# Another order of the norms between FFN and projections, and gate and path products set between the products of projection pieces

### What does this kernel compute?

```python
def modulated(x, i):
    return rmsnorm(x, w['norm_pre'][i]) * (1 + mod[:, 3 * i + 1, None]) + mod[:, 3 * i, None]

def residual(x, out, i, weight):
    return x + weight * mod[:, 3 * i + 2, None] * rmsnorm(out, w['norm_post'][i])

x = residual(x, swiglu(modulated(x, 0), w['ffn_w1'][0], w['ffn_w3'][0], w['ffn_w2'][0]), 0, 0.5)
mix, ctx_tensors = mixer_fn(modulated(x, 1))
x = residual(x, mix, 1, 1.0)
...
# in the mixer: nine projections by w_in, and the GLA's log gates
z = lr.astype(f32) @ w_up[d].astype(f32) + b_up[d].astype(f32)
return (jax.nn.log_sigmoid(z) / GLA_TAU).reshape(B, L, GLA_HEADS, GLA_DK)
```

### What was edited?

In the norms, chunks 2 and 3 are gated as chunks 0 and 1 are: ScalarE scales each block by its gate (`weigh`), VectorE multiplies halves by the reciprocal root (`divide`) and adds them (`add_half`); VectorE's block-wise `gate_blocks` and the whole `add` are gone. The first half of chunk 1's addition moves behind the last evacuation of the down products. The means of `pre1` for chunks 2 and 3 stand earlier among the tile products: four products (12 matmuls) and eight products (24 matmuls).

In the pieces, `gates` becomes `gate(n)`: seven are set one by one between the products of the second span of piece 0, five between those of the first span of piece 1. `paths` becomes `path_totals`, which stays behind piece 6, and `path(t)`, set between the products of piece 7, the last one behind them. ScalarE's and VectorE's work on the gates is put in another order, and the low part of the last log-gate block moves from GpSimd to VectorE.

```diff
-    mean_after = {(0, 1, 7): (pre1, 1), (1, 0, 7): (post, 2), (1, 1, 7): (post, 3), (3, 0, 6): (pre1, 2), (5, 0, 2): (pre1, 3)}
+    mean_after = {(0, 1, 7): (pre1, 1), (1, 0, 7): (post, 2), (1, 1, 7): (post, 3), (3, 0, 2): (pre1, 2), (4, 1, 2): (pre1, 3)}
...
-            def piece(p, middle=lambda: None):
+            def piece(p, between=lambda c, kk: None):
                 s, bank = pw.slot(p), 4 + p % 2
                 pw.ready(pe, p)
                 bank_read(pe, p)
...
                         for kk in range(KB):
                             mm = product3(pe, banks[:, bank, at:at + n], pw.hi[s][:, kk], pw.lo[s][:, kk],
                                           k.h_hi[:, c, kk, 0:n], k.h_lo[:, c, kk, 0:n], kk == 0, kk == KB - 1)
-                        if c == 0:
-                            middle()
+                            if kk < KB - 1:
+                                between(c, kk)
                 else:
                     pe.wait_ge(own_ready, 2)
                     for kk in range(KB):
                         mm = product_pair(pe, banks[:, bank], pw.hi[s][:, kk], pw.lo[s][:, kk], pair(own_h[:, kk]), kk == 0, kk == KB - 1)
+                        if kk < KB - 1:
+                            between(0, kk)
                 mm.then_inc(p_ready, 1)
...
-            def gates():
-
-                pe.wait_ge(lr_done, NSP)
-                pe.wait_ge(gate_in, 16 * 2)
-                pe.wait_ge(gkv_out, TILES)
-                for t in range(TILES):
-                    mm = pe.matmul(banks[:, t // 2, t % 2 * 256:t % 2 * 256 + 256], mx.lr[:, t * P:(t + 1) * P], mx.w_up[:, 0],
-                                   start=True, stop=True)
-                    if t % 2:
-                        mm.then_inc(z_ready, 1)
-                for dr in range(2):
-                    for t in range(2):
-                        mm = pe.matmul(banks[:, 6 + dr, t * 256:t * 256 + 256], mx.lr_own[:, t * P:(t + 1) * P], mx.w_up[:, 1 + dr],
-                                       start=True, stop=True)
+            def gate(n):
+
+                if n == 0:
+                    pe.wait_ge(lr_done, NSP)
+                    pe.wait_ge(gate_in, 16 * 2)
+                    pe.wait_ge(gkv_out, TILES)
+                if n < TILES:
+                    x, w_of = mx.lr[:, n * P:(n + 1) * P], mx.w_up[:, 0]
+                else:
+                    dr, t = divmod(n - TILES, 2)
+                    x, w_of = mx.lr_own[:, t * P:(t + 1) * P], mx.w_up[:, 1 + dr]
+                mm = pe.matmul(gate_bank(n // 2)[:, n % 2 * 256:n % 2 * 256 + 256], x, w_of, start=True, stop=True)
+                if n % 2:
                     mm.then_inc(z_ready, 1)
 
+            def gates_in_first(c, kk):
+                if c:
+                    gate(kk)
+
+            def gates_in_second(c, kk):
+                if c == 0 and kk < 2 * GATES - KB + 1:
+                    gate(KB - 1 + kk)
+
             def totals():
 
                 pe.wait_ge(c_ready, 3)
-                pe.wait_ge(la_split, Z_FAR)
+                pe.wait_ge(la_split, Z_FAR - 1)
+                pe.wait_ge(la_split_vector, 1)
                 for t in range(TILES):
                     pe.matmul(banks[0:2 * TILES, 0, 0:256], tot_r[:, t], la_hi[:, t], start=t == 0, stop=False)
                     mm = pe.matmul(banks[0:2 * TILES, 0, 0:256], tot_r[:, t], la_lo[:, t], start=False, stop=t == TILES - 1)
                 mm.then_inc(t_ready, 1)
 
-            def paths():
+            def path_totals():
 
                 pe.wait_ge(t_out, 1)
                 pe.wait_ge(norm_c_in, 16 * 3)
...
                 for a in range(2):
                     mm = pe.matmul(banks[:, 7, 2 * a:2 * a + 2], mx.t_sb[:, a * P:(a + 1) * P], mx.way_of[:], start=True, stop=True)
                 mm.then_inc(tot_ready, 1)
-                for t in range(TILES):
-                    out = banks[:, t // 2, t % 2 * 256:t % 2 * 256 + 256]
-                    pe.matmul(out, path_r[:, t], la_hi[:, t], start=True, stop=False)
-                    pe.matmul(out, path_r[:, t], la_lo[:, t], start=False, stop=False)
-                    if t == 0:
-                        pe.wait_ge(t_split, 1)
-                    pe.matmul(out, sel_r[:, t], t_hi[:], start=False, stop=False)
-                    mm = pe.matmul(out, sel_r[:, t], t_lo[:], start=False, stop=True)
-                    if t % 2:
-                        mm.then_inc(e_ready, 1)
+
+            def path(t):
+                out = banks[:, t // 2, t % 2 * 256:t % 2 * 256 + 256]
+                pe.matmul(out, path_r[:, t], la_hi[:, t], start=True, stop=False)
+                pe.matmul(out, path_r[:, t], la_lo[:, t], start=False, stop=False)
+                if t == 0:
+                    pe.wait_ge(t_split, 1)
+                pe.matmul(out, sel_r[:, t], t_hi[:], start=False, stop=False)
+                mm = pe.matmul(out, sel_r[:, t], t_lo[:], start=False, stop=True)
+                if t % 2:
+                    mm.then_inc(e_ready, 1)
...
                 if p == 0:
-                    piece(p, gates)
+                    piece(p, gates_in_first)
+                elif p == 1:
+                    piece(p, gates_in_second)
+                elif p == TOTALS + 2:
+                    piece(p, lambda c, kk: path(kk))
+                    path(TILES - 1)
                 else:
                     piece(p)
...
             act.wait_ge(down_evac, NSP * KB * ROUNDS)
             post.square(act, 2)
             post.square(act, 3)
+            post.weigh(act, 2, A_HALF)
+            pre1.root(act, 1)
             rows_out(0)
-            pre1.root(act, 1)
             pre1.round_b(act, 1)
+            post.root(act, 2)
             pre1.round_a(act, 1)
-            post.root(act, 2)
+            post.weigh(act, 2, B_HALF)
+            post.root(act, 3)
             rows_out(1)
-            post.root(act, 3)
+            post.weigh(act, 3, A_HALF)
+            post.weigh(act, 3, B_HALF)
             residual_square(2)
             rows_out(2)
             pre1.root(act, 2)
...
                     fac.round_scores(act)
                     fac.exponentials(act, 0)
                 if p == 0:
-                    for g in range(GATES - 1):
+                    for g in range(GATES - 2):
                         gate_exp(g)
-                piece_out(p)
-                if p == 0:
+                    piece_out(0)
+                    gate_exp(GATES - 2)
+                    piece_high(PAIRS)
                     gate_exp(GATES - 1)
-                    for g in range(Z_FAR):
-                        gate_ln(g)
-                if p + PAIRS < NP:
-                    piece_high(p + PAIRS)
-                if p < 2:
-                    la_high(2 * p)
-                    la_high(2 * p + 1)
+                    gate_ln(0)
+                    gate_ln(1)
+                    piece_out(1)
+                    gate_ln(2)
+                    gate_ln(3)
+                elif p == 1:
+                    piece_high(PAIRS + 1)
+                    la_high(0)
+                    la_high(1)
+                else:
+                    piece_out(p)
+                    if p + PAIRS < NP:
+                        piece_high(p + PAIRS)
+                    if p == 2:
+                        la_high(2)
+                        la_high(3)
                 if p == 4:
                     for g in range(Z_FAR, GATES):
                         gate_ln(g)
...
             pool.wait_ge(norm_c_in, 16 * 3)
             for dst, src in ((tot_r, mx.tot_c), (path_r, mx.path), (sel_r, mx.sel)):
                 pool.tensor_copy(dst[:], src[:]).then_inc(c_ready, 1)
-            for g in range(Z_FAR):
+            for g in range(Z_FAR - 1):
                 pool.wait_ge(la_rounded, g + 1)
                 at = slice(2 * g, 2 * g + 2)
                 pool.tensor_tensor(la_lo[:, at], mx.la[:, at], f32(la_hi[:, at]), ALU.subtract).then_inc(la_split, 1)
...
             evacuate(i, 1, 1)
             dve.wait_ge(x_again[1], 16)
             post.divide(dve, 1, A_HALF)
-            post.add_half(dve, 1, A_HALF)
             post.divide(dve, 1, B_HALF)
             normalised(0, lambda: evacuate(i, 1, 2))
             evacuate(i, 1, 3)
...
             pre1.low_part_a(dve, 0)
             evacuate(i, 1, 6)
             evacuate(i, 1, 7)
+            post.add_half(dve, 1, A_HALF)
             post.add_half(dve, 1, B_HALF)
             pre1.fold(dve, 1)
             normalised(1)
             pre1.low_parts_b(dve, 1)
+            post.invert(dve, 2)
             pre1.low_part_a(dve, 1)
-            post.invert(dve, 2)
-            post.gate_blocks(dve, 2, range(KB))
             dve.wait_ge(x_again[2], 16)
-            post.add(dve, 2)
+            for half in (A_HALF, B_HALF):
+                post.divide(dve, 2, half)
+                post.add_half(dve, 2, half)
             post.invert(dve, 3)
             pre1.fold(dve, 2)
-            post.gate_blocks(dve, 3, range(0, 4))
```

(29 more changed lines are left out.)

### Where does the old version spend its time?

The page is one execution under the profiler, slowest core; times in us unless marked ns, Lnnn a source line. Parts: engine busy times, 40 slices in busy tenths (PEclk is TensorE's granted clock), DMA queues, the critical chain, the costliest instruction groups (busy, mean ns, idle before and its releaser), DMA issues. The chain is left out here.

```text
span 1192.1 us, 15223 instructions; the slowest of 8 cores (1184.0 to 1192.1 us)
## 1 busy us (share of the span) xinstructions
PE 1148.6 (96%) x6152; PEld 993.1 (83%) x6152; DVE 729.9 (61%) x1261; ACT 389.8 (33%) x616; POOL 120.0 (10%) x85
## 2 busy tenths in 40 slices
PE   7999999999999999999999999989999897999995
PEld 7878888888888888888888888878998686899995
DVE  3876546574737556464647372678456676798962
ACT  4242211212111111121121112754353356687751
POOL 0000101010100101010101000330033321000000
PEclk8899999999999999999999999989988899999998
DMA  9903424242331514142423105020234013767950
GB/s 281 331 31 106 127 66 125 71 142 71 106 106 55 152 42 140 55 124 71 141 71 115 62 1 181 1 73 22 75 104 157 1 55 118 232 212 241 290 177 24
DMA packets 31706, 135.82 MB, mean 114 GB/s; under 512 B 4241, under 2 KB 6463, under 8 KB 25747
## 3 DMA queue, kind: packets, MB, share of 16 engines
q1 hardware_dynamic: 31635, 134.84, 36.6%
HBM read 133.68 MB, written 1.14 MB: 113 GB/s over the span
## 5 line engine op out<-in xcount | busy, mean ns | idle before, releaser
L217 PE MATMUL banks<-h_hi,f_hi 128*128 128x512 f32 x704 | 277.3, 394 | 1.5 <-DVE h_lo L395 1.5
L218 PE MATMUL banks<-h_lo,f_hi 128*128 128x512 f32 x704 | 275.6, 391 | 0.0
L219 PE MATMUL banks<-h_hi,f_lo 128*128 128x512 f32 x704 | 275.5, 391 | 0.0
L217 PEld LDWEIGHTS banks<-h_hi,f_hi 128*128 128x128 f32 x704 | 133.2, 189 | 31.0 <-DVE h_lo L395 2.6
L1579 DVE TENSOR_TENSOR f_act<-banks,f_act 128x512 f32<-128x512 f32 x44 | 30.4, 691 | 206.1 <-ACT f_act L1261 206.1
L219 PEld LDWEIGHTS banks<-h_hi,f_lo 128*128 128x128 f32 x704 | 133.2, 189 | 27.9
L218 PEld LDWEIGHTS banks<-h_lo,f_hi 128*128 128x128 f32 x704 | 133.4, 189 | 27.3
L217 PE MATMUL banks<-f_hid_hi,f_hi 128*128 128x512 f32 x352 | 138.6, 394 | 4.3 <-DVE acc L1598 4.3
L1598 DVE TENSOR_TENSOR acc<-banks,acc 128x512 f32<-128x512 f32 x160 | 108.4, 688 | 54.8 <-PE banks L219 54.7
L219 PE MATMUL banks<-f_hid_hi,f_lo 128*128 128x512 f32 x352 | 138.1, 392 | 0.0
L218 PE MATMUL banks<-f_hid_lo,f_hi 128*128 128x512 f32 x352 | 137.9, 392 | 0.0
(11 more groups left out here) (293 smaller groups left out, 1772.7 us busy)
## 6 DMA issues: line engine op xcount, KB each, us to landing
f_raw<-ffn SPq DMA_DIRECT2D x66, 512.0 KB, 4.9
ada<-w_ada SPq DMA_DIRECT2D x28, 1024.0 KB, 6.3
last_raw<-ffn SPq DMA_DIRECT2D x44, 512.0 KB, 5.0
last_raw<-ffn_down SPq DMA_DIRECT2D x16, 704.0 KB, 6.8
ada_first<-w_ada SPq DMA_DIRECT2D x8, 1024.0 KB, 24.7
pw_raw<-w_pw SPq DMA_DIRECT2D x12, 512.0 KB, 5.0
acc<-x SPq DMA_DIRECT2D x4, 1024.0 KB, 20.0
x<-x SPq DMA_DIRECT2D x4, 1024.0 KB, 13.5
```

The costliest lines, as they stand in the source:

```text
L217: pe.matmul(out, w_hi, x_hi, start=first, stop=False, **kw)
L218: pe.matmul(out, w_hi, x_lo, start=False, stop=False, **kw)
L219: return pe.matmul(out, w_lo, x_hi, start=False, stop=last, **kw)
```

### How long did it take before?

| | before |
|---|---|
| median | 1193.77 us |
| lowest | 1193.53 us |
| profiled execution, its own time | 1193.94 us |
| span of its slowest core (core 7) | 1192.1 us |
| spans of the eight cores | 1184.0 to 1192.1 us |
| granted clock of the cores, mean | 0.970 to 0.977 |
| PE busy | 1148.6 us (96%) |
| DVE busy | 729.9 us (61%) |
| ACT busy | 389.8 us (33%) |

### What was expected?

TensorE was taken to bound the kernel, busy 96% of the span; gains of 1.2 + 1.7 + 1.6 + 2.8 + 2.9 + 0.5 = 10.7 us, less 2 us for new waits, took 1193.8 to 1185 us, range 1176 to 1194.

### Did it help?

Run time stayed within half a per cent, down by 0.38%.

| | before | changed |
|---|---|---|
| undisturbed runs | 1192.01, 1193.53, 1193.77 us | 1186.67, 1187.61, 1189.11 us |
| ratio of their times | | 0.9962, 95% interval 0.9947 to 0.9977 |
| spans of the eight cores, profiled execution | 1184.0 to 1192.1 us | 1179.2 to 1184.8 us |

The change wins 0.38% by this ratio, some 4.5 us of 1193.8; the plain means of the three runs on either side differ by 5.3 us. The medians of all six runs, 1202.94 and 1197.74 us, hold executions in which the cores of a die were held at a lower clock, and are not used here.

The account below looks back on a forecast made before the run.

Parts of the forecast that it names:

- a gain of 2.8: At the gates: clock loss won back by spreading the gate products, counted at 2.8 us of 5.1 us lost.
- spread between full products, the gates would let the clock stay up: At the gates: gate products set between full ones may keep the clock up, counted at 2.8 us won.
- still thin: At the gates: an isolated gate product still uses few rows, so only 2.8 of 5.1 us were counted.
- 1.2 us for the addition moved behind the evacuations: Between first FFN and projections: moving one 128x1024 addition shortens TensorE's 4.3 us wait for VectorE's evacuations by 1.2 us.
- 1.7 for the clock: At the norms: half of the clock loss of about 3.5 us behind the evacuation wait is won, 1.7 us.
- 1.6 for the wait for the low parts of a normalised chunk: At the norms: gating on ScalarE, less VectorE work and two earlier means win 1.6 of a 2.0 us wait.
- 2.9 us for the clock: At the paths: spreading the path products may keep the clock up, counted at 2.9 of 5.2 us lost.
- 0.5 for a wait for the low part of the totals: At the paths: the 0.9 us wait for `t_lo` gets a product ahead of it, winning 0.5 us.
- The 2 us taken off for new waits: Whole kernel: 2 us subtracted from the 10.7 us of gains for new waits of the tighter order.
- The strongest way to a slower kernel: Waits of 2.1 + 4.1 us at the earlier means, clock falls, no gain from spreading: about 1207 us; slower: 0.03.

### Why was the prediction wrong?

**The outcome.** The kernel became 0.38% faster where a fall from 1193.8 to 1185 us, 0.7%, was forecast. That the forecast time lies so near the three measured ones, 1186.67 to 1189.11 us, is luck: norms and paths won more than was counted for them, and that made up for most of what the gates lost. The main cause of so small a gain is the spread gate products: they lengthened the stage from the first projection piece to the third from 21.6 to 30.0 us, a loss of 8.3 us where a gain of 2.8 had been counted. With the gates alone put back in one block, and everything else as in the changed kernel, that stage takes 19.9 us and the kernel 1175.45 and 1176.36 us.

**The step that failed: spread between full products, the gates would let the clock stay up.** The granted clock did the opposite: 0.50 over fifteen microseconds at the gates, 0.66 before. With gate products of 128 rows at the same places it stayed at 1.00 and the stage took 16.3 us. So what TensorE did ahead of the fall was to run products of 34 rows; the products set among them did not prevent it. Of the 23 full products behind the first gate, up to the end of the second piece, 16 ran at 1.2 GHz on core 0. Whether the rows alone or also the other data of the replaced products made the difference is open. The prediction had called an isolated gate product "still thin", and that was the mechanism, but it only discounted a gain for it and never priced a loss.

**The term that was missing: a gate costs more when it stands alone.** At 2.4 GHz a gate of 34 rows takes 0.79 us between products and 0.44 in a block, and one of 128 rows 0.43 between products. Twelve times 0.35 us is 4.2 us. By subtraction the other 5.9 of the 10.1 us between the spread and the block (30.0 and 19.9) are the longer time at 1.2 GHz; the granted clock of core 0 from 855 to 895 us, 0.74 against 0.91 in the block, makes it 0.17 x 40, about 7 us. The weight load of the product behind a 34-row gate was not taken ahead: it started with 0.33 us of idle time before it.

**Norms: right, but too small.** Counted: 1.2 us for the addition moved behind the evacuations, 1.7 for the clock, 1.6 for the wait for the low parts of a normalised chunk, 4.5 in all. Measured: 6.2 us up to the first projection of keys and values and 2.6 up to the first piece; the norms alone gave a ratio of 0.9931, over 8 us. The clock loss, counted at half, was won whole: with the wait cut from 4.3 to 0.9 us the clock never fell there, on any core. The wait itself shrank by 3.4 us and not by the 1.2 us of one addition; which of the reordered operations did it has not been tried one by one.

**Paths: right, but too small.** Counted were 2.9 us for the clock and 0.5 for a wait for the low part of the totals (`t_lo`); the stage shrank by 4.6, that wait is gone, and with the paths back in a block the kernel was 0.5%, about 6 us, slower than the changed one. Here each tile's four products of 128 and 16 rows between two full ones take no longer than in a block: 0.86 us a tile in the block, and 1.13 us with a full product of 0.27 in it when spread. On core 0 a weight load started only with its own matmul where the number of rows changed from one product to the next, at the gates (34 rows) and at the paths (16) alike. A tile of the paths has two such changes in either order, while the gates have two in all in a block and two each when spread. That fits the prices: spreading cost the paths nothing and each gate 0.35 us. So the same rearrangement won at the paths and lost at the gates; why the clock stayed up among the spread path products and not among the spread gates is not shown.

**The 2 us taken off for new waits.** One wait of 1.5 us came, at the sixth projection piece, behind a subtraction moved from GpSimd to VectorE; the stage from the third piece to the totals grew by 1.0 us. It stays with the new order of ScalarE's and VectorE's work when the gates go back into a block, and is absent with the norms alone. The strongest way to a slower kernel that the prediction named, waits of TensorE at the two means moved earlier, did not come: the trace shows none. Why the second FFN and the end of the kernel grew by 1.7 us on the median core is open; counted from the stage's start, the FFN's last product ends there at 173.8 us and before at 173.5, so most of the growth lies behind the products.

### What carries over to other kernels?

Before small products are spread between large ones to keep the clock up, count the places where the number of rows changes from one product to the next, in the block and in the spread order. The gates of 34 rows went from two such places to two each, cost 0.79 us instead of 0.44, and took the large products down with them; the paths, with 16 rows in half of their matmuls, had as many before as after and won; gate products of 128 rows, with no such place, cost 0.43 us between large ones. Price a change of several parts by stages in the trace, part by part: here the norms and the paths won 8.8 and 4.6 us and the gates lost 8.3, and only the sum showed in the time. A short wait can cost its length again through the clock: one of 3.4 us was followed by a mean of 0.77 over fifteen us, some 3.5 us lost, one of 0.9 us by none.

### What did the runs show of the hardware?

A weight load of 128 rows behind an fp32 matmul of 34 rows did not run ahead: it started 0.62 us after the matmul's start, with the product that needed it, and after 0.33 us of idle time; behind a matmul of 128 rows, otherwise of the same shape, it started 0.24 us after it, and the product followed 0.03 us later. It was the same at every change between 128 and 34 rows at the twelve spread gates and between 128 and 16 rows at the eight tiles of the paths, on core 0, in either direction: the load started with its own matmul, as at 905.88 and 906.31 us. The Trainium skill, in "TensorE: Matmul & The Clock Gate", section "Step-by-step: what each phase is for", says that the engine takes weight loads ahead of matmuls in flight where their row groups don't conflict or the load goes to the background buffer. Between products of 128 rows the trace agrees, with the load 0.24 us behind the matmul's start; behind the 34-row product it came only at 0.62, and these runs don't tell which of the two conditions failed.

The granted clock fell although the profile shows no idle time of TensorE, whose matmul ends are modelled there: at the gates PE is busy for 15.00 of 15.00 us both in the window in which the clock fell, 0.92, and in the next, 0.50. What it did before the fall was to run fp32 products of 34 rows, singly or in a block; with 128 rows at the same places it stayed at 1.00. With the path products in a block, half of them of 16 rows, it averaged 0.74 over twenty us, and 1.00 with them spread. The run with 128 rows also had other data in those products, and that was not separated.
